# A tile-wise first output stage, and U ahead of V in every gather slot

### What is the reference?

```python
proj = hn @ ev_in_w                                   # layer 0
o_a = hgrn2_mixer(q_raw, f_raw, i_raw, g_raw, lb, gn_w)
y = gelu(s5_scan(u_raw) + d_skip * u_raw)
o_b = y * sigmoid(y @ glu_w)
h = h + concatenate([o_a, o_b]) @ ev_out_w
...
def peer_ffn(xn, w_q, sub_keys, u_tab, v_tab):        # 8 heads, 16 experts each
    q = (xn @ w_q).reshape(n_tok, 8, 2, 128)
    scores = einsum('thcd,ckd->thck', q, sub_keys)    # 2 x 128 keys
    expert_id, gate = top 16 of the 16 x 16 sums of the two top-16 lists
    act = gelu(einsum('td,tkd->tk', xn, u_tab[expert_id]))
    return einsum('tk,tkd->td', gate * act, v_tab[expert_id])
```

### Which lines change?

The output stage of the first group is done by tiles of 128 tokens, with its eight weight chunks in buffers of their own (loaded early, into room that the gather rings use later) in place of the shared weight ring. The half of the projection that reads the HGRN2 output runs before the S5 part is done. The S5 gate runs three of its four parts ahead of the last. The norm, query and scores of the first tile are done before the second tile is finished. The first U gather also waits for the end of both tiles' projection. The second group's input norm moves to a later place in the head, and its sum to another bank. In each slot of a round U is issued ahead of V, and all 16 V sets of round 0 are gathered in round 1, where before the first 10 were gathered in round 0. Some semaphores are merged.

```diff
 # GpSimd, gather_u
+                    if g == 0:
+                        pool.wait_ge(s["first_mm"], 4)
...
                 for k in range(TOPK):
-                    if r > 1 or (r and k >= NV):
-                        gather_v(r - 1, k)
-                    if r == 0 and k >= TOPK - NV:
-                        gather_v(0, k - (TOPK - NV))
                     if r < ROUNDS:
                         gather_u(r, k)
+                    if r:
+                        gather_v(r - 1, k)
 # TensorE
+            def first_rows(t, half, chunks):
+                banks = ((ps[0], ps[1]), (ps[2], ps[4]))[t]
+                for c in chunks:
+                    if half == 0:
+                        pe.wait_ge(s["first_w"], 16 * (4 if c < 4 else DC))
+                    for k in range(4 * half, 4 * half + 4):
+                        mm = pe.matmul(banks[c // 4][:, tl(c % 4)], first_w[c][:, k, :], mix[0][k][:, tl(t)],
+                                       start=(c % 4 == 0 and k == 0), stop=(k == DC - 1), skip_group_check=True)
+                    if half and c % 4 == 3:
+                        mm.then_inc(s["first_mm"], 1)
...
+            def first_query(t):
+                side_free(("q", 0, t - 1))
+                pe.wait_ge(s[("xn_first", "xn_ready")[t]], 1)
+                for c in range(2):
+                    n = WSLOT["q_mm", c]
...
+                    for k in range(DC):
+                        mm = pe.matmul(side[:, GT * c + P * t:GT * c + P * t + P], wring[:, n % NSLOT, k, :],
+                                       xn[:, k, tl(t)], start=(k == 0), stop=(k == DC - 1), skip_group_check=True)
...
+            def first_glu():
...
+                for n in (0, 1):
+                    part(range(3), n)
+                yield 1.5
+                pe.wait_ge(s["hg_root"], 4)
+                for n in (2, 3):
+                    part(range(3), n)
+                yield 5
+                pe.wait_ge(s["mixh_ready"], 4)
+                first_rows(0, 0, range(DC))
+                yield 11.5
+                pe.wait_ge(s["s5_gelu"], 2)
+                for n in range(4):
+                    mm = part((3,), n)
...
-            query(0, 0, 0)
-            query(0, 0, 1)
-            scores(0, 0)
+            pe.wait_ge(s["s5_xy"], ST)
+            first_rows(1, 0, range(3))
+            pe.wait_ge(s["mixu_ready"], 2)
+            first_rows(0, 1, range(DC))
+            first_rows(1, 0, range(3, 6))
+            first_sum(0)
+            first_rows(1, 0, range(6, DC))
+            first_rows(1, 1, range(2))
+            first_query(0)
+            first_scores(0)
+            first_rows(1, 1, range(2, DC))
             to_rows(0, 0)
             to_rows(0, 1)
+            first_sum(1)
+            first_query(1)
+            first_scores(1)
             query(0, 1, 0)
 # VectorE
+            first_added(0)
+            first_apply(0)
             for _ in route(0):
                 pass
+            first_added(1)
+            first_apply(1)
             for r in range(ROUNDS + 1):
```

More of the change, by code:

```diff
@@ L140, in out_at @@
 def out_at(gi):
-    return (-62, 126, back_at(0, 3) + 34, back_at(1, 3) + 34)[gi]
+    return (0, 126, back_at(0, 3) + 34, back_at(1, 3) + 34)[gi]
 def out_step(gi):
-    return 1 if gi == 0 else 1.5
+    return 1.5
 def weight_order():
@@ L161, in weight_order @@
                              (28, 84)[gi // 2] + 2 * q + c))
-        for c in range(8):
-            todo.append((out_at(gi) + out_step(gi) * c, 1, "o_mm", 8 * gi + c, (20, 76)[gi // 2] + c))
+        if gi:
+            for c in range(8):
+                todo.append((out_at(gi) + out_step(gi) * c, 1, "o_mm", 8 * (gi - 1) + c, (20, 76)[gi // 2] + c))
     for m in range(2):
@@ L178, in side_order @@
 def side_order():
-    todo = [(-6, "q", 0, 0), (-5, "sc", 0, 0), (-4, "x", 0, 0), (-3, "x", 0, 1), (-2, "q", 0, 1), (-1, "sc", 0, 1)]
+    todo = [(-8, "q", 0, -1), (-7, "sc", 0, -1), (-6, "x", 0, 0), (-5, "x", 0, 1), (-4, "q", 0, 0), (-3, "sc", 0, 0),
+            (-2, "q", 0, 1), (-1, "sc", 0, 1)]
     for gi in range(4):
@@ L287, in trunk @@
         halves = scr[:, :, :].rearrange("p a (b t) -> p (a b) t", b=2)
-        halves1 = region(7296, DC, GT)
+        halves1 = region(0, DC, GT)
+        first_w = [region(9728 + 1024 * c if c < 4 else 17920 + 1024 * c, DC, P) for c in range(DC)]
+        first_sq2 = [region(40200 + 1024 * t, DC, P) for t in range(2)]
         turn_pair = cols[:, 480:512].rearrange("p (s w) -> p s w", w=2)
@@ L439, in trunk @@
             "g_sq", "g_sum", "g_root", "mix1_ready", "out_added", "hsq_ready", "hsum", "h_root", "xn_ready",
+            "first_w", "first_mm", "xn_first", "q_first",
             "q_mm", "m_mm", "o_mm", "side_mm", "side_done", "na_exp", "na_ready",
@@ L481, in _ @@
             sp.dma_start(glu_w2[0], glu_w).then_inc(s["glu_loaded"], 16)
+            for c in range(4):
+                sp.dma_start(first_w[c], wall[20 + c]).then_inc(s["first_w"], 16)
             for n in range(NSLOT, len(WEIGHTS)):
+                if n == 14:
+                    sp.wait_ge(s["k0_ready"], 1)
+                    for c in range(4, DC):
+                        sp.dma_start(first_w[c], wall[20 + c]).then_inc(s["first_w"], 16)
                 if WROUND[n] < 0:
@@ L524, in _ @@
             pool.iota(col, [[1, P]], base=0, channel_multiplier=0).then_inc(s["const_pool"], 1)
-            pool.memset(lanes0, 0.0).then_inc(s["lanes_zero"], 1)
+            pool.memset(lanes0, 0.0).then_inc(s["const_pool"], 1)
             def gather_u(g, k):
@@ L575, in norm_sum @@
                         pe.wait_ge(s["sq_ready"], 2 * g + k // 4 + 1)
-                    mm = pe.matmul(ps[(2, 5)[g]][:, 0:GT], mean_d[:, :], (halves, halves1)[g][:, k, :], start=(k == 0),
+                    mm = pe.matmul(ps[(2, 6)[g]][:, 0:GT], mean_d[:, :], (halves, halves1)[g][:, k, :], start=(k == 0),
                                    stop=(k == DC - 1))
@@ L583, in second_norm @@
             def second_norm():
+                pe.wait_ge(s["u_ready"], 4)
                 norm_sum(1)
@@ L625, in to_rows @@
                 side_free(("x", t, i))
-                pe.wait_ge(s["xn_ready"], t // 2 + 1)
+                if t == 0:
+                    pe.wait_ge(s["xn_first"], 1)
+                else:
+                    pe.wait_ge(s["xn_ready"], t // 2 + 1)
                 for k in range(4):
@@ L795, in head_in @@
                             pe.wait_ge(s["u_ready"], 8)
-                    if n == 1 and j == 1:
-                        pe.wait_ge(s["root_ready"], 2)
                     if j >= 2:
@@ new lines, in first_sum @@
+            def first_sum(t):
+                for k in range(DC):
+                    if k % 4 == 0:
+                        pe.wait_ge(s["hsq_ready"], 2 * t + k // 4 + 1)
+                    mm = pe.matmul(ps[(3, 5)[t]][:, 0:P], mean_d[:, :], first_sq2[t][:, k, :], start=(k == 0),
+                                   stop=(k == DC - 1))
+                mm.then_inc(s["hsum"], 1)
+            def first_query(t):
[3 more added lines that the diff above has]
+                    n = WSLOT["q_mm", c]
+                    if t == 0:
+                        pe.wait_ge(w_arrived[n % NSLOT], 16 * (n // NSLOT + 1))
+                    for k in range(DC):
+                        mm = pe.matmul(side[:, GT * c + P * t:GT * c + P * t + P], wring[:, n % NSLOT, k, :],
+                                       xn[:, k, tl(t)], start=(k == 0), stop=(k == DC - 1), skip_group_check=True)
+                    if t:
+                        mm.then_inc(s["q_mm"], 1)
+                if t == 0:
+                    mm.then_inc(s["q_first"], 1)
@@ new lines, in first_scores, with part @@
+            def first_scores(t):
+                side_free(("sc", 0, t - 1))
+                for j in (2 * t, 2 * t + 1):
+                    mm = pe.matmul(side[:, tl(j)], pq[:, j % 2, tl(t)], keys[:, 0, j % 2, :], start=(j % 2 == 0),
+                                   stop=(j % 2 == 1), skip_group_check=True)
+                mm.then_inc(s["side_mm"], 1)
+            def first_glu():
+                def part(ks, n):
+                    o = ps[(6, 5)[n // 2]][:, GT * (n % 2):GT * (n % 2) + GT]
+                    for k in ks:
+                        mm = pe.matmul(o, glu_w2[0][:, k, P * n:P * n + P], uT[:, k, :], start=(n % 2 + k == 0),
+                                       stop=(k == 3), skip_group_check=True)
+                    return mm
+                pe.wait_ge(s["s5_gelu"], 1)
+                pe.wait_ge(s["glu_loaded"], 16)
+                pe.wait_ge(s["root_ready"], 2)
+                for n in (0, 1):
[11 more added lines that the diff above has]
+                    mm = part((3,), n)
+                    if n % 2:
+                        mm.then_inc(s["s5_glu"], 1)
@@ L847, in glu @@
             def glu(g):
-                pe.wait_ge(s["s5_gelu"], g + 1)
-                pe.wait_ge(s["glu_loaded"], 16 * (g + 1))
```

(116 more changed lines are left out.)

9 lines of the change are left out of this document (3 added, 6 removed).

### Where does the old version spend its time?

How to read it: one execution, slowest core, us unless ns; L and a number is a source line. 1 busy time by engine, 2 the same in 40 slices (tenths; PEclk the granted TensorE clock), 3 DMA queues, 4 the chain that set the end, 5 groups by cost and what they waited for, 6 DMA issues and landing times.

```text
span 3162.5 us, 33144 instructions
## 1 busy us (share of the span) xinstructions
PE 2254.5 (71%) x11320; PEld 1309.5 (41%) x11320; DVE 2256.1 (71%) x6177; ACT 741.8 (23%) x1272; POOL 2182.8 (69%) x2065
## 2 busy tenths in 40 slices
PE   7987787576656887786766789887756665555555
PEld 6766554342212565564412566665512322111111
DVE  7737878766667787888666777787676766677673
ACT  4422222121011433452101334443111110111000
POOL 0006877777777777777777777777777777777774
PEclk9888788787778899998878899998878877777778
DMA  4229999999999999999999999999999999999997
GB/s 159 67 71 359 376 387 405 383 409 409 409 409 405 406 400 403 409 407 401 409 409 409 406 377 408 409 405 381 399 409 409 408 409 406 408 405 405 403 407 288
DMA packets 330985, 1189.17 MB, mean 376 GB/s; under 512 B 36160, under 2 KB 42304, under 8 KB 330560
## 3 DMA queue, kind: packets, MB, share of 16 engines
q0 software_dynamic: 294912, 1073.87, 86.0%
q1 hardware_dynamic: 35904, 113.17, 9.5%
HBM read 1184.80 MB, written 2.10 MB: 375 GB/s over the span
## 4 chain that ended last, share of the span: by engine, by line
POOL 38%; DMA 21%; PE 18%; issue 14%; DVE 6%; ACT 2%; POOLq 0%; SPq 0%; ACTq 0%; DVEq 0%
POOL arena L547 20%; POOL arena L535 18%; DMA arena<-u_tab,cols 16%; PE ps L594 8%; DMA arena<-v_tab,cols 5%; PE ps L658 4%; DVE arena L1877 2%; DVE arena L1978 0%; PE ps L949 0%; PE ps L831 0%; PE ps L671 0%; PE ps L972 0%; PE ps L969 0%; PE ps L673 0%; DVE arena L1991 0%
## 5 line engine op out<-in xcount | busy, mean ns | idle before, releaser
L1877 DVE CUSTOM_DVE_ANT_0 arena<-arena 128x1024 f32<-128x1024 f32 x1024 | 1252.3, 1223 | 705.8 <-DMA arena<-u_tab,cols 702.3
L535 POOL DMA_INDIRECT arena<-u_tab,cols x1024 | 1057.8, 1033 | 598.7 <-issue 299.6
L547 POOL DMA_INDIRECT arena<-v_tab,cols x1024 | 1120.8, 1095 | 354.7 <-issue 288.6
L658 PE MATMUL ps<-arena,scr 128*32 128x512 f32 x4096 | 903.5, 747 | 352.0 <-DMA arena<-v_tab,cols 261.7
L594 PE MATMUL ps<-arena,wring 128*128 128x256 f32 x3200 | 797.0, 405 | 38.9 <-ACT arena L1349 13.8
L594 PEld LDWEIGHTS ps<-arena,wring 128*128 128x128 f32 x3200 | 636.1, 204 | 190.7 <-issue 58.6
L658 PEld LDWEIGHTS ps<-arena,scr 128*32 128x32 f32 x4096 | 157.2, 124 | 885.9 <-DMA arena<-v_tab,cols 503.4
L644 PE MATMUL ps<-sel,scr 128*128 128x16 f32 x128 | 34.9, 352 | 327.5 <-DVE scr L1888 327.5
L644 PEld LDWEIGHTS ps<-sel,scr 128*128 128x128 f32 x128 | 29.5, 285 | 374.2 <-DVE scr L1888 373.7
L1193 ACT ACTIVATE cols<-cols 128x16 f32<-128x16 f32 x64 | 13.8, 216 | 723.7 <-DVE cols L1877 723.6
L1188 ACT ACTIVATE cols<-cols 128x16 f32<-128x16 f32 x64 | 19.7, 308 | 530.9 <-DVE cols L1821 530.6
(11 more groups left out here) (374 smaller groups left out, 2564.7 us busy)
## 6 DMA issues: line engine op xcount, KB each, us to landing
wring<-wall SPq DMA_DIRECT2D x200, 512.0 KB, 6.8
arena<-u_tab,cols POOLq DMA_INDIRECT x1024, 10.4
arena<-v_tab,cols POOLq DMA_INDIRECT x1024, 10.5
h<-xT SPq DMA_DIRECT2D x2, 1024.0 KB, 11.2
arena<-glu_w SPq DMA_DIRECT2D x2, 1024.0 KB
out<-arena SPq DMA_DIRECT2D x4, 512.0 KB, 11.8
arena<-s_b SPq DMA_DIRECT2D x1, 512.0 KB, 8.8
arena<-s_bt SPq DMA_DIRECT2D x1, 512.0 KB, 9.6
```

Of the source, the lines that this page charges most:

```text
L535: pool.indirect_dma_start(out=uring[:, at % NU, :], out_offset=None, in_=u_tab, in_offset=bass.IndirectOffsetOnAxis(ap=ids[g % 2][:, k:k + ...
L547: pool.indirect_dma_start(out=vring[:, at % NV, :], out_offset=None, in_=v_tab, in_offset=bass.IndirectOffsetOnAxis(ap=vids[g % 3][:, k:k ...
L658: mm = pe.matmul(ps[4 + half][32 * j:32 * j + 32, :], wdiag[:, n, :], vring[:, at % NV, T * half:T * half + T], start=(g % PH == 0 and b = ...
L1877: dve.tensor_tensor_reduce(uring[:, at % NU, :], uring[:, at % NU, :], xtok[:, g // PH % 2, :], 1.0, 0.0, ALU.mult, ALU.add, dots[g % 2][: ...
```

### How fast was the old version?

| | before |
|---|---|
| median of 3 runs | 3163.32 us (3163.19 to 3172.94) |
| profiled execution: its own time, span | 3164.18 us, 3162.5 us |
| TensorE, VectorE, GpSimd busy | 2254.5, 2256.1, 2182.8 us |
| moved by the DMA | 1189.17 MB, mean 376 GB/s |
| of it by the gathers | 1073.87 MB |
| DMA by fortieths of the span, first five | 159, 67, 71, 359, 376 GB/s |
| share of the chain that ended last | GpSimd 38%, DMA 21%, TensorE 18%, issue 14%, VectorE 6% |

### Did it help?

Run time stayed within half a per cent, down by 0.39%.

The changed kernel takes 3153.54 us (median of 16 runs, 3145.96 to 3159.51); the kernel before takes 3165.03 us in the same comparison. The ratio is 0.9961 with a 95% interval of 0.9951 to 0.9970: 0.39% faster, some 12 us, about half of the 22 us forecast, and just past the slow end of the forecast range of 3128 to 3153 us. The profiled execution has a span of 3151.1 us against 3162.5.

A forecast was written before the change was run, and what follows sets the result against it. The DMA was taken to bound the kernel from the first gather on, after a serial head. 25 us from the earlier first gather less 3 in round 0 gave 22 us: 3141 us, range 3128 to 3153.

The forecast's parts named there:

- The head: Serial stretch before the first gather at 236.57 us: gains of 27 us less 2, first gather near 211.
- The query, the scores and the routing: End of the serial stretch before the first gather: query 8.84 to about 3 us, scores 1.16 to 0.6, routing unchanged.
- the gate's "32 matmuls": S5 gate before the output projection: 32 matmuls of 7.17 us become 4 behind the last part, some 1 us; 6 go.
- The four gains: Before the first gather: gate 6, output projection through norm 15, query 6, scores 0.5, together 27 us.
- What the first gather gains is what the time gains: Whole kernel: time shortens by about the first gather's 25 us, less 3 for DMA left idle in round 0.
- The V sets of round 0: Rounds 0 and 1: ten V sets left for round 1, 13 us at 406 GB/s, little new loss, charged 3 us.
- the bad case: Round 0 paced by VectorE alone, 13 us lost, rearranged head and late V costing another 15: 3166 us.
- U ahead of V: Gather order in the rounds: should change nothing in a stretch that the DMA fills.

### Why was the prediction right about the sign and wrong about the size?

**The main cause.** The second head's scores come at 238.9 us in both kernels, and round 1 cannot be routed without them. The gain is that from there on VectorE no longer waits for U sets in round 0: 12.5 us before, none after. Round 1 therefore starts 26.4 us behind the scores and not 36.5, which is 10.2 us earlier (265.3 against 275.5 us). The ten V sets that moved from round 0 into round 1 took nothing back, as the DMA had room there: rounds 1 and 2 moved 350 and 355 GB/s before, 380 and 408 after. At the start of round 2, with the same sets issued, the lead is 12.6 us, and the kernel is some 12 us faster (ratio 0.9961). It is not the first gather's 22.2 us. With that gather held back by 18.1 us the changed kernel kept its time (0.9967, interval 0.9956 to 0.9978); with 27.9 us of extra matmuls ahead of the second head's query, and the first gather left early, it lost some 30 us (1.0055).

**The head, right to 3 us.** Forecast: the first gather near 211 us, 25 us earlier. Measured: 214.3, 22.2 us earlier. From the last part of the S5 gate to the first query it takes 20.6 us where it took 39.2, so 18.6 us are saved where 19 were forecast. But that last part begins 2.3 us later than before (178.61 against 176.35 us), which was not forecast. The query, the scores and the routing gave 5.9 us of 6.5: the first tile's query fell from 8.84 to 3.84 us, where about 3 was estimated, and the routing stayed. One reading was wrong: a matmul here leaves two records, so the gate's "32 matmuls" were 16 and the 4 that were to take 1 us take 2.00. The four gains add up to 27.5 us and not to 27.

**"What the first gather gains is what the time gains", the step that failed.** I took the DMA to bound the kernel from the first gather on and the head to end there. But the head is a chain with two ends. The second head's scores come behind both tiles' norms and the first head's queries on TensorE, and they began at 238.9 us before and after. The second tile's part of that chain waits for the first head's routing as well: VectorE adds its projection at 214.2 us, though TensorE has ended it at 209.6. A ring of six U buffers does not let GpSimd run ahead further than six sets past VectorE, and VectorE stood 13.26 us between its first product and the next operation, for expert numbers that TensorE spreads behind the second head's query. So the DMA stood partly idle from 214 to 265 us, at 265, 157 and 324 GB/s in three stretches, 19 us of transfer at 406 GB/s. I had charged 3 us, which set the 13 us of the ten missing V sets against the room in the early rounds. The room was there; round 0 lost more. An estimate from the rates, with 406 GB/s as full, closes the sum: the first gather is 22.2 us earlier, round 0 has 16.7 us more of idle DMA (19.1 against 2.4), rounds 1 and 2 have 10.3 us less (2.7 against 13.0), which makes 15.8 us; the trace has a lead of 14.8 at the start of round 3.

**The V sets of round 0, wrong sign.** I charged their absence as a small loss, up to 13 us in the bad case. The old kernel with the new gather order alone, all V sets of round 0 in round 1 and U ahead of V, ran at 0.9961, as fast as the whole change. Before, the DMA was nearly full in round 0 (share 0.98, 381 GB/s), and ten V sets went between the U sets for which VectorE waited. Without them that wait fell from 12.5 to 5.3 us, and the V sets went where there was room. The run changes both things at once, so it does not show what each is worth.

**U ahead of V, no change where the DMA is full: as forecast.** From 400 to 3150 us the DMA moves 402 GB/s before and 400 after. No run had this order by itself.

**The two halves overlap.** The new output stage alone ran at 0.9963, the order alone at 0.9961, both together at 0.9961. Round 1 starts 4.6, 6.7 and 10.2 us earlier with them, so there the halves nearly add up; at the start of round 5 the leads are 10.1, 12.6 and 14.7 us, and what levels them in between is not shown. Also open is whether feeding the DMA in the idle stretch gains a little more. The kernel that did it, with seven products ahead of VectorE's wait, the expert numbers of V spread earlier and ten V sets back in round 0, ran at 0.9950, with an interval of 0.9931 to 0.9969, and its trace is 3.3 us ahead of the change's at the start of round 12.

### What carries over to other kernels?

When a pipeline starts earlier, ask of the second item, not of the first, what releases it: an early start is only worth what the next stage can follow, and a ring of a few buffers caps the rest. A bandwidth-bound kernel may have a stretch at its start that is bound by a chain; there, prefetching what is needed later can delay what is needed now. Two deliberate delays, one on each suspected end, told which of them carries the time: 18.1 us on the first gather cost nothing clear of the noise, 27.9 us on the second head's part some 30.

### What was not expected of the hardware?

One float32 matmul leaves two records in this trace: 64 matmuls of 256 columns stood as 128, with 27.89 us, 0.22 us a record. And executions of one kernel differ by several microseconds, some of it long after the part that was changed. The new output stage with the old gather order ran from 3152.53 to 3169.00 us, and its profiled execution was the longest: it is 10.5 us ahead of the kernel before at round 12 and loses some 18 us between rounds 24 and 28, at a DMA rate of 373 GB/s from 1300 to 1520 us where the kernel before has 405. The cause stays open. The medians, not the single spans, carry the comparison for that reason.
